# Routing gates of a product-key expert layer: a scatter with addition into DRAM in place of one-hot products

## The edit

The gates are no longer built by products. GpSimd clears a table in DRAM (16 stores of 1.5 MB, during the query blocks). VectorE works out the cell of each picked expert. From U tile 28 on GpSimd issues 384 indirect DMAs, one for each of 3 token tiles and 128 picks, of 128 cells of 4 bytes each, which add the gates into the table (one expert may be picked by several heads). Before a head's scatters of a token tile it waits for the head before. No U tile is weighed any longer, and all V tiles are. The first group of gates and activations loads after all scatters and all spills have landed.

```diff
-    G_d = nc.dram_tensor("gates", (P, 3 * P // 32, NKEYS * 32), F32, kind="Internal").ap()
+    G_d = nc.dram_tensor("gates", (P, NKEYS, 3 * P), F32, kind="Internal").ap()
@@ sync
-                group(0, 0, True)
+                for t in range(DT):
+                    sp.wait_ge(added[t], 16 * PICKED)
+                for b in range(2):
+                    sp.wait_ge(a_stored[b], 32 * (TILES // 2))
+                group(0, 0, True)
@@ gpsimd
+                pool.memset(zeros, 0.0).then_inc(zero_made, 1)
...
+                for n in range(NPART):
+                    if n >= Q:
+                        rest_of(n, n % 4)
+                    pool.dma_start(G_d[:, n * GT:(n + 1) * GT, :].rearrange("p n c -> p (n c)"), zeros).then_inc(zeroed, 16)
                 with pool.Fori(0, FIRST // 4) as i:
                     for r in range(4):
                         rest_of(4 * i + (U0 + r), r)
-                with pool.Fori(0, LAPS) as i:
-                    for b in range(2):
-                        store(2 * i + b, b)
+                g_cells = G_d.rearrange("p n (c o) -> (p n c) o", o=1)
+                pool.wait_ge(zeroed, 16 * NPART)
+                pool.wait_ge(tok_done, 3)
+                pool.wait_ge(named, 1)
+                for h in range(NH):
+                    for t in range(DT):
+                        if h:
+                            pool.wait_ge(added[t], 16 * TOPK * h)
+                        for s in range(h * TOPK, (h + 1) * TOPK):
+                            pool.indirect_dma_start(g_cells, bass.IndirectOffsetOnAxis(ap=g_cell[:, t, s:s + 1], axis=0),
+                                                    tok[:, 2, t, s:s + 1], None, compute_op=ALU.add).then_inc(added[t], 16)
@@ tensor
-                with pe.Fori(0, LAPS) as i:
-                    for t in range(PER_LAP):
...
-                        tile(PER_LAP * i + (U0 + FIRST + t), t, lambda: gates(2 * t))
-                        gates(2 * t + 1)
-                with pe.Fori((FIRST + MIDDLE) // 4, TILES // 4) as i:
+                with pe.Fori(0, TILES // 4) as i:
                     for r in range(4):
                         tile(4 * i + (U0 + r), r)
@@ vector
+                for t in range(DT):
+                    link(dve.scalar_tensor_tensor(out=partf[:, t, :], in0=tok[:, 0, t, :], scalar=float(NKEYS), in1=tok[:, 1, t, :],
+                                                  op0=ALU.mult, op1=ALU.add))
+                    link(dve.tensor_scalar(partf[:, t, :], partf[:, t, :], float(DTOK), lane[:, t:t + 1], ALU.mult, ALU.add))
+                dve.tensor_copy(g_cell[:], partf[:, 0:DT, :]).then_inc(named, 1)
...
-                    if v + 1 < WEIGHED:
+                    if v + 1 < TILES:
                         weigh(v + 1)
```

More of the change, by code:

```diff
@@ L882, in peer @@
     TILES, Q = NKEYS, 2
-    FIRST, MIDDLE, WEIGHED = 28, 48, 80
+    FIRST = 28
     DT = TT - 1
@@ L886, in peer @@
     PICKED = NH * TOPK
[L887 to L891, removed]
     GT = 8
@@ L897, in peer @@
     FETCH = 16
-    assert FIRST + MIDDLE < WEIGHED and PER_LAP % 4 == 0 and B_LAP == 2 * B_SUB
+    assert FIRST % 4 == 0 and TILES // GT == NPART
     NARROW = (4, TOPK), (TOPK - 4, 4)
@@ L908, in peer @@
         normed = Normed(ctx, nc, "p_normed", hot[:, 2], hot[:, 3])
-        hot_i = hot[:, 0:2].rearrange("p a b (c n) -> p (a b) c n", c=BATCH)
-        hot_j = hot[:, 2:4].rearrange("p a b (c n) -> p (a b) c n", c=BATCH)
         big = sb("big", [P, 4, 4 * TOK])
@@ L933, in peer @@
         tok = sb("tok", [P, 3, TT, NH * TOPK])
[L934 to L939, removed]
+        iota = sb("iota", [P, TOPK])
+        rows = sb("rows", [P, AHEAD, D])
+        zeros = rows[:].rearrange("p r d -> p (r d)")[:, 0:GT * DTOK]
         w_hi, w_lo = sb("w_hi", [P, 2, DTOK], F32R), sb("w_lo", [P, 2, DTOK], F32R)
-        lane = sb("lane", [P, 1])
+        lane = sb("lane", [P, TT])
+        g_cell = sb("g_cell", [P, DT, PICKED], U32)
         v_row, a_cell = sb("v_row", [P, PICKED], U32), sb("a_cell", [P, PICKED], U32)
@@ L947, in peer @@
         keys_in, scored, picked, step = sem("keys_in"), sem("scored"), sem("picked"), sem("step")
[L948 to L953, removed]
+        iota_done, less_done, exp_done, tok_done = sem("iota_done"), sem("less_done"), sem("exp_done"), sem("tok_done")
+        a_stored = [sem("a_stored0"), sem("a_stored1")]
+        zero_made, zeroed, added = sem("zero_made"), sem("zeroed"), [sem(f"added{t}") for t in range(DT)]
         named, row_in = sem("named"), [sem(f"row_in{r}") for r in range(AHEAD)]
@@ L964, in peer @@
         BEHIND = 5
-        def batches(p):
-            return range(p * B_LAP // (2 * PER_LAP), (p + 1) * B_LAP // (2 * PER_LAP))
         with nc.Block() as block:
@@ L975, in u_load, with spill @@
                     sp.dma_start(raw[:, r, :], U_d[bass.ds(tile, 1)].rearrange("o p n -> p (o n)")).then_inc(landed[r], 16)
[L977 to L981, removed]
+                def spill(tile, e):
+                    sp.wait_ge(kept, tile + (U0 + 1))
                     sp.dma_start(A_d[:, bass.ds(tile, 1), :].rearrange("p o n -> p (o n)"), q[:, e, 0:DTOK]).then_inc(a_stored[e], 16)
@@ L987, in v_load, with group @@
                     sp.dma_start(raw[:, r, :], V_d[:, bass.ds(tile, 1), :].rearrange("p o n -> p (o n)")).then_inc(landed[r], 16)
-                def group(g, gp, first=False, gates=True):
+                def group(g, gp, first=False):
                     if not first:
                         sp.wait_ge(w_done, GT * g - GT)
-                    if gates:
-                        sp.dma_start(G[gp].rearrange("p (s n) -> p s n", s=SUBS),
-                                     G_d[:, :, bass.ds(g * (GT * SUB), GT * SUB)]).then_inc(g_in[gp], 16)
+                    sp.dma_start(G[gp].rearrange("p (n c) -> p n c", n=GT), G_d[:, bass.ds(GT * g, GT), :]).then_inc(g_in[gp], 16)
                     sp.dma_start(act_in[gp].rearrange("p (n c) -> p n c", n=GT), A_d[:, bass.ds(GT * g, GT), :]).then_inc(a_in[gp], 16)
@@ L1006, in _ @@
                         spill(t - BEHIND, (t - BEHIND) % 2)
-                turn = (WEIGHED + BEHIND) // 4
-                with sp.Fori(2, turn) as i:
+                with sp.Fori(2, TILES // 4) as i:
                     for r in range(4):
@@ L1011, in _ @@
                         spill(4 * i + (r - BEHIND), (r - BEHIND) % 2)
[L1012 to L1019, removed]
-                for b in range(2):
-                    sp.wait_ge(g_stored[b], 16 * (SUBS // 2))
-                group(0, 0, True)
-                for t in range(TILES - 8, TILES):
-                    u_load(t + U0, t, t % 4)
-                    spill(t - BEHIND, (t - BEHIND) % 2, t - BEHIND - WEIGHED + 1)
                 for t in range(TILES - BEHIND, TILES):
@@ L1028, in _ @@
                         v_load(t - TILES + BEHIND, t - TILES + BEHIND)
-                    spill(t, t % 2, t - WEIGHED + 1)
+                    spill(t, t % 2)
+                for t in range(DT):
[3 more added lines that the diff above has]
+                group(0, 0, True)
                 sp.wait_ge(projected, BLOCKS)
@@ L1033, in _ @@
                     v_load(t, t % 4)
-                def pair(i, gates):
+                with sp.Fori(1, GROUPS // 2) as i:
                     for gp in range(2):
-                        group(2 * i + gp, gp, gates=gates)
+                        group(2 * i + gp, gp)
                         for t in range(GT):
                             v_load(2 * GT * i + (GT * gp + t), t % 4)
[L1041 to L1044, removed]
             @block.gpsimd
@@ L1050, in rest_of @@
                     pool.tensor_tensor(lo[:, r % 2, :], raw[:, r, :], hi[:, r % 2, :].bitcast(F32), ALU.subtract).then_inc(lo_ready, 1)
[L1052 to L1057, removed]
+                pool.memset(zeros, 0.0).then_inc(zero_made, 1)
+                for t in range(TT):
+                    pool.iota(lane[:, t:t + 1], [[1, 1]], base=t * P, channel_multiplier=1, allow_small_or_imprecise_dtypes=True).then_inc(iota_done, 1)
                 pool.iota(iota[:], [[1, TOPK]], base=0, channel_multiplier=0, allow_small_or_imprecise_dtypes=True).then_inc(iota_done, 1)
-                pool.iota(names[:], [[1, NKEYS]], base=0, channel_multiplier=0, allow_small_or_imprecise_dtypes=True).then_inc(iota_done, 1)
+                pool.wait_ge(zero_made, 1)
                 pool.wait_ge(lo_ready, Q)
-                for n in range(Q, NPART):
-                    rest_of(n, n % 4)
+                for n in range(NPART):
+                    if n >= Q:
+                        rest_of(n, n % 4)
+                    pool.dma_start(G_d[:, n * GT:(n + 1) * GT, :].rearrange("p n c -> p (n c)"), zeros).then_inc(zeroed, 16)
                 with pool.Fori(0, FIRST // 4) as i:
@@ L1081, in fetch_cell @@
                                             bass.IndirectOffsetOnAxis(ap=a_cell[:, s:s + 1], axis=0)).then_inc(cell_in[s // FETCH], 16)
```

(111 more changed lines are left out.)

## The program it belongs to

```python
cand_i = top_i[:, :, 0, :, None] * PEER_N_KEYS + top_i[:, :, 1, None, :]
best_s, pos = lax.top_k(cand_s, PEER_TOPK)
idx = jnp.take_along_axis(cand_i, pos, axis=-1)
g = jax.nn.softmax(best_s, axis=-1)
act = jax.nn.gelu(jnp.einsum('cd,chkd->chk', xb, expert_u[idx]), approximate=False)
return jnp.einsum('chk,chkd->cd', g * act, expert_v[idx])
```

## Baseline

| | |
|---|---|
| time, median of 3 runs (us) | 2536.86 (2536.26 to 2540.31) |
| the profiled execution: time, span (us) | 2526.22, 2524.6 |
| busy: PE, DVE, ACT, POOL | 93%, 57%, 32%, 27% |
| software (GpSimd) DMA queue, share of 16 engines | 10.8% |
| last gelu of a U tile starts (us from the span's start) | 1315.55 |
| mean clock granted to TensorE, of full speed | 0.963 |

### Profiler output for the unedited kernel

One profiled execution on the slowest core, in us unless ns is written; L12 is line 12 of the kernel. 1 busy time (PEld: TensorE's weight loads), 2 busy tenths in 40 slices (PEclk: granted clock), 3 DMA queues, 4 the chain that ended last, 5 costly groups with the idle time before them and its releaser, 6 DMA issues. The chain is left out here.

```text
span 2524.6 us, 33211 instructions
## 1 busy us (share of the span) xinstructions
PE 2359.9 (93%) x11707; PEld 2018.3 (80%) x11707; DVE 1430.6 (57%) x2472; ACT 819.1 (32%) x1236; POOL 688.8 (27%) x502
## 2 busy tenths in 40 slices
PE   5978977999999999999999999999977988999999
PEld 4756755888788888888879999999965766788787
DVE  3367534899766666323336888877757453433322
ACT  2243432222333333322223333333333342333311
POOL 5039900345300000000008888874200300000000
PEclk8988978999999999999999999999998899999999
DMA  6213312234455545655647999998822101232222
GB/s 224 84 59 109 113 47 84 80 117 137 139 174 179 174 173 191 227 171 193 212 166 277 340 357 361 360 321 318 293 78 70 42 9 60 74 100 99 90 88 90
DMA packets 146796, 408.82 MB, mean 162 GB/s; under 512 B 18464, under 2 KB 67488, under 8 KB 142752
## 3 DMA queue, kind: packets, MB, share of 16 engines
q1 hardware_dynamic: 120064, 306.09, 35.8%
q0 software_dynamic: 26656, 101.79, 10.8%
HBM read 347.00 MB, written 60.82 MB: 162 GB/s over the span
## 5 line engine op out<-in xcount | busy, mean ns | idle before, releaser
L1304 DVE TENSOR_TENSOR p_lo<-p_raw,p_hi 128x1024 fp32r<-128x1024 f32 x230 | 282.0, 1226 | 443.7 <-ACT p_hi L1198 308.5
L58 PE MATMUL ps<-p_h_hi,p_hi 128*128 128x512 f32 x1152 | 459.9, 399 | 14.3 <-DMA p_big<-keys_d 11.1
L59 PE MATMUL ps<-p_h_lo,p_hi 128*128 128x512 f32 x1152 | 450.1, 391 | 0.0
L60 PE MATMUL ps<-p_h_hi,p_lo 128*128 128x512 f32 x1152 | 449.7, 390 | 0.0
L58 PE MATMUL ps<-p_w_hi,p_hi 128*128 128x384 f32 x1024 | 346.9, 339 | 7.7 <-DVE p_w_lo L1457 7.7
L60 PE MATMUL ps<-p_w_hi,p_lo 128*128 128x384 f32 x1024 | 346.4, 338 | 0.0
L59 PE MATMUL ps<-p_w_lo,p_hi 128*128 128x384 f32 x1024 | 346.3, 338 | 0.0
L1198 ACT ACTIVATE p_hi<-p_raw 128x1024 fp32r<-128x1024 f32 x144 | 152.5, 1059 | 412.4 <-PE ps L60 412.4
L58 PEld LDWEIGHTS ps<-p_h_hi,p_hi 128*128 128x128 f32 x1152 | 217.5, 189 | 58.1 <-DMA p_big<-keys_d 12.0
L60 PEld LDWEIGHTS ps<-p_h_hi,p_lo 128*128 128x128 f32 x1152 | 216.8, 188 | 45.3
L59 PEld LDWEIGHTS ps<-p_h_lo,p_hi 128*128 128x128 f32 x1152 | 217.4, 189 | 41.2
(11 more groups left out here) (343 smaller groups left out, 3962.2 us busy)
## 6 DMA issues: line engine op xcount, KB each, us to landing
p_raw<-U_d SPq DMA_DIRECT2D x128, 512.0 KB, 3.6
p_raw<-V_d SPq DMA_DIRECT2D x128, 512.0 KB, 5.6
a_w_raw<-w_ada_d SPq DMA_DIRECT2D x48, 512.0 KB, 3.5
activations<-p_q SPq DMA_DIRECT2D x128, 192.0 KB, 1.9
gates<-p_dense POOLq DMA_DIRECT2D x12, 2048.0 KB, 9.2
f_raw<-w_gu_d SPq DMA_DIRECT2D x44, 512.0 KB, 3.4
p_big<-activations SPq DMA_DIRECT2D x8, 1536.0 KB, 13.1
p_h_lo<-activations SPq DMA_DIRECT2D x8, 1536.0 KB, 14.6
```

The costliest lines, as they stand in the source:

```text
L58: pe.matmul(out, w_hi, x_hi, start=start, stop=False)
L59: pe.matmul(out, w_hi, x_lo, start=False, stop=False)
L60: return pe.matmul(out, w_lo, x_hi, start=False, stop=stop)
L1304: dve.tensor_tensor(lo[:, r % 2, :], raw[:, r, :], hi[:, r % 2, :].bitcast(F32), ALU.subtract).then_inc(lo_ready, 1)
```

## Measured

The kernel now needs 3.2% more time.

The changed kernel takes 2617.86 us (median of 8 runs), the kernel before 2536.56 us beside it: a ratio of 1.0322, with a 95% interval of 1.0303 to 1.034. It is slower by 81 us, where 72 us less were forecast. The profiled execution took 2617.22 us, its span is 2615.4 us.

The account below looks back on a forecast made before the run. TensorE was taken to bound the U tiles, with the scatters done on GpSimd before they end. From 2537 us, 88 us of gate products were subtracted and 16 us for late loads added: 2465 us, range 2448 to 2620 us.

Parts of the forecast that it names:

- The gain: U tiles: without gate products TensorE needs 14.7 us less per lap of eight tiles, 88 us over six laps.
- The scatter: GpSimd beside the U tiles: 384 scatters at 1.40 us each, 538 us in all, done near 1211 us.
- Break-even: GpSimd's scatters: the time for each at which the change would neither gain nor lose, near 1.63 us.
- The late first loads: Between U and V tiles: gates and activations load after the last spill, some 22 us of idle TensorE, 16 us charged.
- The way to the other side: GpSimd's scatters: adding reads the old cell too, 1.95 us each, end at 1422 us, about 2660 us; slower had 0.42.

Follow-up runs that it names:

- run 9: Not a follow-up run: "run" is a verb here, the V tiles run 9 us shorter than before (536.2 against 545.3 us).

## Review

### Why the prediction was wrong

The main cause of the measured outcome: an indirect DMA that adds holds GpSimd for 1.55 us and 0.30 us of issue, 1.886 us on average with some longer ones, and there are 384 of them, 724 us in all. They start at 675 us and end at 1398 us, 172 us after the last U tile is stored (1227 us); the V tiles need the finished gates, so TensorE stands still for 190 us. With the addition alone taken out (plain scatters of the same cells) the kernel took 2443.81 us, 174 us less than the changed one and 3.6% less than the kernel before.

- The gain: taking the gate products off TensorE was to free 88 us of the U tiles, worked out from the number of matmuls in a window with the gates and without. The U tiles end 89.5 us earlier, so this step was right.
- The scatter: it was priced like a gather of 128 cells, 0.94 to 1.81 us plus 0.30 us of issue, and set at 1.40 us since VectorE is lightly loaded then; GpSimd was to be done near 1211 us, 16 us ahead of the U tiles. This is the step that failed. For a plain scatter the estimate is about right (1.36 us with its issue, last issue at 1197 us); the addition, which had no row in the trace, makes it 1.886 us. Over 384 that is 724 us instead of 538 us. Break-even was put near 1.63 us, only 16% above the estimate.
- The late first loads: 22 us of idle time were foreseen between the U and the V tiles and 16 us charged. With half of the scatters left out, so that none is waited for, the idle time is 16.5 us, against 4.39 us before. The V tiles behind it run 9 us shorter than before (536.2 against 545.3 us), so the net cost is 3 us and the charge was too high: that kernel gains 93.5 us by the medians (2441.22 against 2534.76 us; 84.9 us by the spans of the two profiled executions), where the forecast without waits was 72 us. Some 5 of the 9 us are lost around a second wait of 3.3 us that TensorE has in the kernel before: in the 20 us from 1378.94 us it gets 87 products through, at a mean granted clock of 0.91, where 117 at 1.00 are usual. The rest was not traced to a cause.
- The way to the other side, that adding also reads the old cell and takes 1.95 us, gave 2660 us with GpSimd 195 us behind. What happened is close to that, 1.886 us and 172 us behind, but it stood as the less likely branch (0.42). The range ended at 2620 us, below this branch's own time, and that the measured 2617.86 us still lies inside it is luck. With 172 us behind, the prediction's own sum gives 2465 + 172 = 2637 us; of the 19 us too many some 8 are the charge for the late loads, which cost 185.65 - 172.3 - 5.0 = 8 us here, not 16. The DMA engines do handle an adding scatter differently (143.5 packets for 128 cells and 79.7 for 64, one more for each cell, against 31.9 for a plain one of 128); that this is why GpSimd takes longer is not shown.

### What to carry to other kernels

Work moved from the engine that sets the time to an idle one is free only up to a deadline: divide the time until its result is needed by the number of instructions, and look at how near the nearest known price lies. Here 1.44 us were to be had for each of 384 scatters until the U tiles' end; a gather took 1.24 us with its issue at best and the estimate was 1.40 us, which left little room for an operation that no row had shown. Where break-even is only a sixth above the estimate and the price a guess, put the weight on both sides evenly, or measure the one instruction first.

### What the runs showed of the hardware

- An indirect DMA of 128 cells of 4 bytes that meets no other instruction holds GpSimd for 0.94 to 0.95 us as a gather, 0.96 us as a plain scatter and 1.55 us as an adding one; with 64 cells the adding one takes 1.42 us. The Trainium skill ("DMA: Bandwidth & Descriptors", Anatomy of one DMA — SWDGE (gpsimd) path) calls descriptor generation a small, variable part of a DMA's fixed cost. Here, with 384 small DMAs one behind the other, GpSimd's 724 us set the end, while each lands 3.5 us after its issue; how much of a scatter's 1.55 us is the writing of descriptors no run shows.
- An adding scatter of 128 cells makes 143.5 packets and a plain one 31.9, by the software queue's counts.
- What VectorE does to such a DMA depends on when it starts. In the four kernels with scatters, all 217 scatters that start in the midst of a VectorE split of the weights (1.23 us, one in each U tile) are longer by the rest of that split, less 0.11 to 0.14 us; all others but the first of each kernel lie within 0.03 us of the median, even if a split begins while they run. With plain scatters this hits 95 of the 384 (most of them take 1.34 instead of 0.96 us), with adding ones 13. So the longer time of the adding scatters is not VectorE's doing. That the split is the cause is read from the times of all of them; no run moved the splits.
